# Constant products in TensorE's waits, and one expert's second products moved in the last step

## What was changed

`stay_busy(n, bank, data)` multiplies n times a 128x128 part of `data` with a 128x512 part of it into a PSUM bank that is overwritten later; nothing reads the results. It is called ahead of eight waits. In step 55, the last, `down_b(54)` stands behind `up_b(55)` and no longer behind `down_a(54)`.

```diff
+            def stay_busy(n, bank, data):
+                for i in range(n):
+                    mm(ps[:, bank, :], data[:, 0:P], data[:, 0:512], start=True, stop=True)
...
+                if l == 0:
+                    stay_busy(3, 3, cst)
                 pe.wait_ge(sem("cmp_windows"), due("pe", "cmp_windows"))
...
+                stay_busy(1, 3, cst)
                 pe.wait_ge(sem("ret_in_sbuf"), due("pe", "ret_in_sbuf", 4))
...
+            pe.wait_ge(sem("cleared"), due("pe", "cleared"))
+            stay_busy(3, 3, resets.rearrange("p g t -> p (g t)"))
             pe.wait_ge(sem("ident_loaded"), due("pe", "ident_loaded", 16))
...
+            stay_busy(3, 3, cst)
             pe.wait_ge(sem("lru_conv"), due("pe", "lru_conv"))
...
                 if t == 0:
+                    stay_busy(1, 1, cst)
                     norm_T(hrows, [1])
             last.then_inc(sem("router_psum"), up("router_psum"))
+            stay_busy(4, 1, cst)
             pe.wait_ge(sem("chosen"), due("pe", "chosen"))
...
             with pe.If(fullest <= 8 * BIG):
+                stay_busy(2, 1, cst)
                 pe.wait_ge(sem("picked"), due("pe", "picked", 2 * NT))
...
                     if g == 0:
+                        stay_busy(4, 1, cst)
                         pe.wait_ge(sem("slots_a"), due("pe", "slots_a"))
                         up_b(g)
                     up_a(g, 0)
...
                     if g:
                         up_b(g)
+                    if g == PAIRS * UPS - 1:
+                        down_b(g - 1)
                     extra(g)
                     up_a(g, 1)
                     if g:
                         down_a(g - 1)
+                    if 0 < g < PAIRS * UPS - 1:
                         down_b(g - 1)
                 turn(PAIRS * UPS - 1)
                 down_b(PAIRS * UPS - 1)
```

## The program it belongs to

```python
def moe_swiglu(hn, router, w1, w3, w2):
    logits = (t @ router).astype(jnp.float32)
    top_vals, top_idx = lax.top_k(logits, TOP_K)          # 2 of 8
    top_w = jax.nn.softmax(top_vals, axis=-1)
    gates = jnp.sum(top_w[..., None] * jax.nn.one_hot(top_idx, N_EXPERTS), axis=1)
    out = jnp.zeros_like(t)
    for e in range(N_EXPERTS):                            # hidden width 3584
        h_e = jax.nn.silu(t @ w1[e]) * (t @ w3[e])
        out = out + gates[:, e:e + 1] * (h_e @ w2[e])
...
    return rms_norm_2(h, norm_final)
```

## Where the time went without the edit

| what | value |
|---|---|
| time, median of 3 (range) | 2817.12 us (2816.22 to 2820.75) |
| profiled execution, time / span | 2812.53 us / 2810.6 us |
| mean granted clock of TensorE | 0.991 |
| busy: PE, VectorE, ScalarE | 97%, 61%, 17% |
| chain that ended last | PE 86%, VectorE 7%, DMA 5% |
| granted clock, 1872 to 1880 / 1880 to 1890 / 1895 to 1901 us | 0.84 / 0.50 / 1.00 |
| granted clock, 50 to 53 us / 2789 to 2793 us | 0.50 / 0.60 |
| L1605, `up_b`, 56 steps | 207.3 us, so 3.70 us a step |
| L1641, `down_b`, 56 steps | 107.5 us, so 1.92 us a step |
| L1287, 128x512 products, 296 records, two for each product | 138.9 us, so 0.94 us a product |

### One profiled run, no edit

One profiled execution on the slowest core, in us unless ns is written; L12 is line 12 of the kernel. 1 busy time (PEld: TensorE's weight loads), 2 busy tenths in 40 slices (PEclk: granted clock), 3 DMA queues, 4 the chain that ended last, 5 costly groups with the idle time before them and its releaser, 6 DMA issues.

```text
span 2810.6 us, 48927 instructions
## 1 busy us (share of the span) xinstructions
PE 2718.3 (97%) x21024; PEld 2085.7 (74%) x21024; DVE 1723.4 (61%) x2990; ACT 470.0 (17%) x926; POOL 97.9 (3%) x130
## 2 busy tenths in 40 slices
PE   7999999999999999999999999988999999999998
PEld 6689877776778979777776887556777777777775
DVE  2554455776355436587554674237777878878876
ACT  2230212101212121200133111211111111111111
POOL 0011300000001130000000000000000000000000
PEclk9999999999999999999999999989999999999999
DMA  6232342543333135344343343329999999999995
GB/s 241 98 150 76 134 157 100 204 178 151 113 116 116 73 135 184 147 175 160 122 145 138 146 177 121 127 102 390 409 385 387 414 391 382 415 393 376 414 417 237
DMA packets 56942, 617.90 MB, mean 220 GB/s; under 512 B 6544, under 2 KB 6800, under 8 KB 8720
## 3 DMA queue, kind: packets, MB, share of 16 engines
q1 hardware_dynamic: 54576, 603.27, 54.6%
q0 software_dynamic: 2144, 11.45, 1.0%
HBM read 613.64 MB, written 1.05 MB: 219 GB/s over the span
## 4 chain that ended last, share of the span: by engine, by line
PE 86%; DVE 7%; DMA 5%; ACT 1%; issue 1%; SPq 0%; DVEq 0%; ACTq 0%
PE ps L1595 11%; PE ps L767 10%; PE ps L1275 10%; PE ps L1287 8%; PE ps L1605 7%; PE ps L1129 6%; PE ps L1619 5%; PE ps L799 5%; PE ps L1107 4%; PE ps L1641 3%; PE ps L748 2%; DMA fbT<-in_od_exp_w 2%; PE ps L1141 2%; PE ps L842 1%; PE ps L1253 1%; PE ps L1295 1%
## 5 line engine op out<-in xcount | busy, mean ns | idle before, releaser
L1605 PE MATMUL ps<-fbT,work 128*64 128x256 f32 x1792 | 207.3, 384 | 3.3 <-DMA fbT<-in_od_exp_w 3.3
L1129 PE MATMUL ps<-hT,slabA 128*128 128x256 f32 x832 | 188.9, 380 | 1.1 <-ACT work L1903 1.1
L1605 PEld LDWEIGHTS ps<-fbT,work 128*64 128x64 f32 x1792 | 124.7, 138 | 71.7 <-issue 15.7
L1129 PEld LDWEIGHTS ps<-hT,slabA 128*128 128x128 f32 x832 | 155.7, 190 | 23.4 <-ACT work L1903 1.9
L1595 PE MATMUL ps<-prm,hT 128*64 128x128 f32 x2688 | 167.4, 273 | 3.1 <-DVE resets L3052 2.4
L767 PE MATMUL ps<-hT,slabA 128*128 128x256 f32 x736 | 164.4, 383 | 1.9 <-DMA slabA<-in_ev_w_in 1.5
L1595 PEld LDWEIGHTS ps<-prm,hT 128*64 128x64 f32 x2688 | 150.7, 136 | 13.3 <-issue 4.0
L2178 DVE TENSOR_TENSOR work<-work 128x256 f32<-128x256 f32 (+2 forms) x201 | 81.1, 404 | 126.3 <-ACT work L1875 97.4
L767 PEld LDWEIGHTS ps<-hT,slabA 128*128 128x128 f32 x736 | 139.6, 192 | 22.2 <-DMA slabA<-in_ev_w_in 1.7
L1275 PEld LDWEIGHTS ps<-work 128*128 128x128 f32 x1152 | 139.5, 192 | 21.5 <-issue 21.0
L1275 PE MATMUL ps<-work 128*128 128x128 f32 x1152 | 143.9, 275 | 0.1
(11 more groups left out here) (454 smaller groups left out, 4688.1 us busy)
## 6 DMA issues: line engine op xcount, KB each, us to landing
slabA<-in_od_exp_w SPq DMA_DIRECT2D x56, 2048.0 KB, 12.0
fbT<-in_od_exp_w SPq DMA_DIRECT2D x56, 2048.0 KB, 9.9
slabB<-in_od_exp_w SPq DMA_DIRECT2D x56, 1024.0 KB, 11.5
fbT<-in_od_exp_w SPq DMA_DIRECT2D x56, 1024.0 KB, 12.3
slabA<-in_w_in SPq DMA_DIRECT2D x24, 2048.0 KB, 8.1
slabA<-in_mlp_w SPq DMA_DIRECT2D x16, 2048.0 KB, 9.3
slabB<-in_mlp_w SPq DMA_DIRECT2D x32, 1024.0 KB, 4.8
slabA<-in_ev_ffn_w SPq DMA_DIRECT2D x11, 2048.0 KB, 7.8
```

Source lines behind the costliest of these rows:

```text
L1129: last = mm(ps[:, b, 0:T], side["gates"][:, k, c % 4 * P:(c % 4 + 1) * P], hT[:, k, :], start=(k == 0), stop=(k == KD - 1))
L1605: last = mm(ps[SMALL * j:SMALL * (j + 1), 1, 0:2 * P].rearrange("p (w n) -> p w n", w=2), xs[:, k, :], v[:, k, :, j * P:(j + 1) * P], star ...
```

## Measured

Run time stayed within half a per cent, down by 0.32%.

| | before | after |
|---|---|---|
| median of 11 executions each (range), us | 2818.32 (2814.10 to 2822.73) | 2810.89 (2804.96 to 2814.76) |
| ratio, with its 95% interval | | 0.9968 (0.9960 to 0.9977) |
| profiled execution, time / span, us | 2812.53 / 2810.6 | 2813.52 / 2811.7 |
| mean granted clock of the profiled execution | 0.991 | 0.993 |

By the medians the kernel is 7.4 us faster, by the ratio 9.0 us (6.5 to 11.3 us), clear of no change. The two profiled executions do not show it: the one of before is shorter than every timed execution of before, and the one of after is the second longest of its eleven. So the traces tell what moved, and the times tell what it is worth.

A forecast was written before the change was run, and what follows sets the result against it. TensorE, busy for 97% of the span, was taken as the bound, so only waits and lower-clock stretches could shrink. 2.3 + 0.3 + 2.7 + 3.0 = 8.3 us gave about 2809 us; predicted 2809.5 us, range 2804.5 to 2816.5.

The forecast's parts named there:

- filler at the start: Before the first transposes: half of the first 48 products run cold, and the filler saves about 2.3 us.
- keys, retention, convolution: Fillers at these three places stand in waits as long as they are; given 0.3 us together.
- four fillers from the router on: From the router to the first expert product: holding the clock was to give about 2.7 us.
- the move at the end: Last step: its last second product starts about 1.4 us earlier and, at full clock, ends 3.0 us earlier.
- if the filler holds the clock: Around the router: 1.7 us fall away ahead of the top-2, less some 0.9 us of filler overhang.
- way to no gain: Router clock falls anyway, four fillers take some 7 us, overhanging 4.5 us; end's gain halved: about 2818 us.
- the copy decides: Last step: with the buffer free some 5 us earlier, the input's copy, moved 1.7 us later, sets the product's start.
- The expert steps between the first and the last: Expert stage: its steps gain nothing from the filler, which stands outside them.

## Looking back

### Why the total came out right and its parts did not

The main cause of the gain is three fillers ahead of the router, at the waits of the compressed keys, the retention and the convolution: a kernel with only these took 2812.07 us against 2819.75 us (ratio 0.9973, interval 0.9963 to 0.9984), which is as much as the whole change (2810.89 against 2818.32 us, 0.9968). TensorE idles there for 3.55, 2.16 and 3.14 us in the trace of before. The clock falls to 1.2 GHz behind the wait at the retention and the convolution in some executions, and among the narrow products of the keys in every trace, and the products then run at half speed. The fillers do not shorten the waits; they make these stretches rarer or shorter. The gain shows ahead of the router: its first product starts at 1866.35 to 1871.71 us in the four traces with all three fillers and at 1872.94 to 1876.69 us in the four with none of them, 5.4 us earlier in the mean (three of the first four and one of the others also have the filler at the start). With the three fillers the mean granted clock over the executions rose from 0.9877 to 0.9904.

The predicted 2809.5 us lies 1.4 us from the measured 2810.89 us, but by errors that cancel: that the total fits is luck. Term by term, with what a kernel that had only that part gave, by its ratio:

| term | predicted, us | measured, us |
|---|---|---|
| filler at the start | 2.3 faster | 1.7 faster (4.8 faster to 1.1 slower) |
| keys, retention, convolution | 0.3 faster | 7.6 faster (4.5 to 10.4 faster) |
| four fillers from the router on | 2.7 faster | 0.8 slower (2.0 faster to 3.7 slower) |
| the move at the end | 3.0 faster | 1.7 faster (4.2 faster to 0.6 slower) |

Only the second of these is clear of no change. The four add up to 10.2 us, and the whole change gave 9.0 us by its ratio (6.5 to 11.3).

**The fillers inside the blocks: the step that failed most.** The prediction said that these stand in waits as long as they are, that the clock falls at the keys, but there behind narrow products, and gave the three 0.3 us. They gave 7.6 us. That the clock falls at the keys, and not for the wait alone, held: from 44 to 60 us its mean lay below 1 in all eleven traces, and the second layer's keys, with no wait ahead of them, ran at 0.50 from 734 to 740 us in the trace of before. What failed is that a filler ahead of them is worth next to nothing: without it that mean was 0.79 in three traces and 0.57 in three, with it 0.79 in three and 0.89 in two. The prediction read the clock from one execution, and in that one the convolution's clock was full (3.72 us for its products), while the fall at the retention is there and has no place in its sum. But how long the clock stays low at the keys, and whether it falls at the other two, changes from execution to execution. In the eleven traces, of kernels with and without the fillers:

- The keys of the first layer took 8.8 to 9.8 us in the six without their filler and 6.6 to 8.7 us in the five with it; the means are 9.3 and 7.6 us. With the products just ahead and the 16 just behind, the stretch from 26.74 to 63.13 us of the trace of before, the means are 37.8 and 35.5 us.
- The retention of the first layer lost about 1 us to a half-clock stretch in five of six traces without the filler, and in two of five with it. In the second layer it fell to half clock in two of six without and in two of five with it, so there the traces show no gain.
- The convolution's products took 5.41 us instead of 3.72 us in two of six without the filler, and in none of five with it.

Each filler alone gave 2.0, 2.0 and 1.4 us, none of them clear of no change; the three together gave 7.6 us. How these divide among the three stays open.

**The start: the filler can save what was predicted, but it did not last.** The first 48 products took 8.14 us cold and take 5.62 us where the filler warmed the clock and it held over the wait for the weights. It held in two of four traces with that filler; in the other two they took 7.14 and 7.25 us. In the trace of the kernel with this filler alone it held and the keys started 2.84 us earlier; the keys then lost 0.85 us and the 16 products behind them 1.67 us to a longer stretch at half clock, and at 63 us nothing was left. The 1.7 us of that kernel are not clear of no change. The Trainium skill ("TensorE: Matmul & The Clock Gate", section "Part 1: The HAM clock gate") says that the number of slow products differs between runs of the same kernel with the gate's phase when the kernel starts; these traces agree, with 7.29 to 8.47 us for those 48 products in the seven kernels that have no filler there, each traced once and all the same up to these products.

**The router: the step "if the filler holds the clock" failed.** The prediction counted 1.7 us for it, less 0.9 us for the fillers' overhang, and 1.5 us for the first expert product; that adds up to 2.3 us and not to its 2.7 us, and by its own rows the overhang is 1.0 us (3.6 - 2.56). One filler between the router's two groups does not hold it: the second group took 3.58 us in the trace after the change, as before. The four fillers that follow then begin at half clock, take 5.12 us instead of the 3.60 us that the last four take in the same trace, and hold up the token counts, which begin 14.80 us after the router's first product where they began 12.89 us after it. The counts rank the experts, the ranking addresses the weights, and so the first expert product starts 30.25 us after the router's first one in place of 28.63 us. It then runs at the full clock, 3.67 us in place of 5.21 us: 1.6 us lost, 1.5 us given back. Over all traces the balance is worse: the first expert product starts 30.25 to 31.37 us after the router's first one in the three with these fillers and 28.27 to 29.13 us in the eight without, and in three of those eight it ran at the full clock anyway. This is the prediction's own way to no gain: it named 4.5 us for the overhang, and from the second router products to the counts the three traces lost 2.25 to 2.60 us.

**The end: the copy decides, as predicted, but it moved by 2.7 us and not by 1.7 us.** The prediction left out that the moved product needs its own weights earlier too: it waited 0.90 us for them, and the larger expert's next products began at 2779.14 us against 2776.45 us. All that the copy waits for moved with them. So the last product started 15.92 us after the last step began, against 16.12 us, where 1.4 us were predicted. TensorE still idles for 2.77 us ahead of it, and at 1.2 GHz it takes 3.68 us, so the full clock that the sum counted on did not come back. The Trainium skill (the same page, section "HAM oscillation — how this bites in real kernels") describes a wait on a transfer that slows the products behind it; here the trace shows the same behind a wait on VectorE. From the start of the last step to the end of the span the two traces with the move take 37.3 and 38.9 us, and the nine without it 37.5 to 40.0 us. The trace that the prediction read, with 37.7 us, lies at the short end of these, and how much the move gives is not shown. The move alone gave 2816.65 against 2818.28 us (0.9994, interval 0.9985 to 1.0002).

**What held.** The expert steps between the first and the last gained nothing, as said: from the first expert product to the start of the last step 871.89 us pass after (1900.91 to 2772.80) and 871.38 us before (1901.57 to 2772.95).

### What to carry to other kernels

Where TensorE waits some 2 to 4 us in a kernel that is otherwise bound by it, as in the three places here, try filling the wait with products that end before the data come, and price it by what happens behind the wait over many executions, not by the granted clock of one profile. Count a filler that may run at half clock at up to twice its length (here 5.12 to 5.46 us in place of 3.60 us) before putting it ahead of something that others wait for. Before a product is moved up to free a buffer, see whether its own data are there by then, and which wait comes last once the old one is gone.

### What the runs showed of the hardware that was not expected

- A higher granted clock is not time gained. With only the router's fillers the mean clock over the executions was 0.9905 against 0.9884, which would be 5.9 us of 2818 us, and the kernel took as long as before (ratio 1.0003). Part of the higher clock lay ahead of the first expert product, where fillers ran and TensorE waited: after the change its mean over 1876 to 1902 us was 0.87, against 0.66 before.
- The second layer's compressed keys have no filler in any of these kernels, and yet took 8.1 to 8.6 us in the six traces without the filler of the first layer, and 6.7 to 8.4 us, with four of five at 7.2 us or less, in those with it. What carries over some 685 us from one layer to the next was not tested and is left open.
- The same kernel spreads over some 12 us: 31 executions of the kernel before lay between 2814.05 and 2825.65 us, with granted clocks of 0.985 to 0.991, the slowest one at the lowest clock.
